# The conv taps' block diagonals made on GpSimd from taps and a fixed pattern, in an eight-core diffusion trunk step

## The chip, the cores and the metric

The program runs on 8 cores of one Trainium2 chip, the same program on each, with other data. Cores 0 to 3 each take four of the prompt's sixteen sequences of 256 tokens, cores 4 to 7 one sample of 1024 tokens each, so that every core works on 1024 tokens by 1024 features. The metric is the device time of the slowest core in microseconds (us), and the median over the runs.

Engine names are those of the profile: PE (TensorE, matmuls), DVE (VectorE), ACT (ScalarE), POOL (GpSimd), SP (SyncE, which only issues DMAs here).

## What is computed

Two layers, cut to what matters here:

```
def _layer(x, mod, s0, ...):
    h = _rms_norm(x, g_norm1) * (1.0 + sc1) + sh1
    proj = h @ w_in                      # conv pair a, gMLP pair uv, pooling p, retention r
    ya = _conformer_conv(a, ...)         # gate, depthwise conv over 31 taps, norm, silu, @ pw
    yb = _chunk_gmlp(uv, gmlp_ws, gmlp_b)
    yc = _multiscale_pool(p, pool_w, pool_scale)   # window means of 2, 4, 8, 16, minus p
    yd, s_new = _retention(r, ...)       # q, k, v, masked scores, a running state
    x = x + ga1 * (concat([ya, yb, yc, yd]) @ w_out)
    h = _rms_norm(x, g_norm2) * (1.0 + sc2) + sh2
    gt, up = split(h @ w_ffn_in)
    x = x + ga2 * ((silu(gt) * up) @ w_ffn_out)
```

The depthwise convolution (each of 256 channels has 31 taps of its own) is done on PE: for each block of 32 channels the stationary operand is a 128 x 32 matrix that holds, in each of four 32 x 32 squares, taps on the diagonal and zeros elsewhere. There are 4 blocks x 34 such matrices for each half `ti` of the channels, 4352 bf16 words a partition, called the chunk `('dg', l, ti)`.

## The kernel before

**Weights.** All weights pass through a ring of four slots in SBUF (`wring`, 4352 bf16 words a partition each) and four more homes that are free at some time (`HOME_Y`, `HOME_SQ`, `HOME_N`). `_chunk_order` is a table written by hand: the order of the chunks and the home of each. POOL walks that table (`pool_load`): it waits until the last reader of the home's previous chunk is done (`chunk_read`), and issues the DMA, which casts float32 to bf16. The order in layer 0 around the change is: `conv` into slot 0, `dg` 0 into slot 1 (before it: the query weights `rq`), `dg` 1 into slot 2 (before it: `pool`), `gu` (the gate and gMLP weights) into slot 3 (before it: `vv`, the value weights), the modulation chunk `ada` 7, then the output projection `wo`.

**POOL's other work.** POOL also computes. `pool_windows(l, ti)` makes the running sums of pooling from the projected `pp` by repeated adds of shifted views between `pA` and `pB` (window 2, 4, and for `ti` 1 also 8 and 16; lines L1515, L1518, L1522, L1525), then mends the edges (L1532, four small ones). `pool_scales` is a part of the first norm (L1496). A dictionary says after which chunk each stands:

```
windows_after = {('dg', 0, 1): (0, 1), ('wo', 0, 1): (0, 0), ('dg', 1, 1): (1, 1), ('ada', 1, 8): (1, 0)}
```

**PE's order** in a layer is fixed by hand: `pe_heads` (queries and keys, L483 with the rotation L489), `pe_pool_proj`, `pe_values` (L537, eight value tiles, with the transposes of the keys of head `c` behind tile `c` for `c` < 4, L528), `pe_conv_proj` (L483, between them the outer products `pe_outer` of the retention state, L555), `pe_attention` (scores L595, conv taps L612 in `pe_taps`, read-out L635), `pe_gated`, `pe_out_proj` (L767), `pe_ffn` (L483, L796). The transposes take their PSUM tile from a ring of two (`turn`), so the transposes of head 2 wait until DVE has read head 0; so do the outer products with DVE's state steps:

```
pT = turn.take(e, 'tp', l, h).bitcast(BF16)
```

**DVE's order** after the heads of layer 0: `dve_decay` (L1167, eight products of `dmaskT` with a table, both in SBUF; L1170), `dve_mod_fin` (L1111, L1113), then `dve_keys_queries`: four reads of the transposed keys (L1208, from PSUM), four scalings of the queries (L1213, from SBUF), then `dve_conv_gate`, with the state steps `dve_state` (L1225, both inputs in SBUF; L1233 and L1235, one in PSUM) between the conv gates (L1256). `dve_pool_diff` (L1241) reads the running sums later, at step 2 of the attention loop for `ti` 1. In layer 1 the decay stands at the end of the feed-forward of layer 0, not here.

Of the kernel before, what the change touches and what calls it, by code (L numbers as in the profile page):

```python
# [8 lines left out]
BF16 = mybir.dt.bfloat16  # L9
ALU = mybir.AluOpType  # L10
# [10 lines left out]
NTAP = (8, 9, 9, 8)  # L21
# [112 lines left out]
def _spbf_layout():  # L134
    off = {}
    cur = 0

    def add(name, n):
        nonlocal cur
        off[name] = (cur, n)  # L140
        cur += n
    add('conv_pw', 1024)
    add('wsT', 1024)
    add('pool_bd', 512)
    add('ident', 128)
    add('Pm', 128)
    return off, cur


# [3 lines left out]
class Ring:  # L153
# [25 lines left out]
    def of(self, *key):  # L179
# [1 line left out]


CHUNK_KINDS = (('ada', 24, 4096), ('rk', 2, 4096), ('rq', 2, 4096), ('pool', 2, 2048), ('vv', 2, 4096), ('conv', 2, 4096),
               ('dg', 4, 4352), ('gu', 2, 4096), ('wo', 4, 4096), ('ffi', 22, 4096), ('ffo', 16, 2816))


def _chunk_order():
# [49 lines left out]
def _emit(counts, final):  # L237
    nc = bass.Bass("TRN2", target_bir_lowering=False)
    dram_in = lambda n, s: nc.dram_tensor(n, s, F32, kind="ExternalInput").ap()
# [2 lines left out]
    d_bf = dram_in("spbf", [128, NB])  # L242
    d_rope = dram_in("rope", [128, 160])
    d_row = dram_in("crow", [128, 1024])
    d_s0 = dram_in("s0", [128, 2, 256])
    d_w = {kind: dram_in("w_" + kind, [n, 128, words]) for kind, n, words in CHUNK_KINDS}
    words_of = {kind: words for kind, _, words in CHUNK_KINDS}
# [3 lines left out]
    with contextlib.ExitStack() as st:  # L251
        prog = Prog(nc, st, counts, final)
# [104 lines left out]
        homes = [wring[:, i, :] for i in range(NSLOT)]  # L357
# [3 lines left out]
        big = Ring(prog, "big", ps[0:3])  # L361
# [73 lines left out]
        def w_here(name):  # L435

            i = chunk_no[name]
            return slot_in[slot_of[i]].sem, slot_in[slot_of[i]].at(i)
# [161 lines left out]
        def pe_taps(e, l, ti, f):  # L600

            if f == 0:
                e.wait_ge(*w_here(('dg', l, ti)))
                e.wait_ge(h_edge.sem, h_edge.at(l, ti, 1))
            if f % 2 == 0:
                big.take(e, 'conv', l, ti, f // 2)
            pst = big.of('conv', l, ti, f // 2)
            dg = wview(('dg', l, ti))
            for d in range(NTAP[f]):
                x = 4 + TAP0[f] + d  # L610
                for b in range(4):
                    ins = e.matmul(pst[b * 32:(b + 1) * 32, f % 2 * 256:(f % 2 + 1) * 256].rearrange("p (s t) -> p s t", s=4),  # L612
                                   lhsT=dg[:, b, sum(NTAP[:f]) + d, :], rhs=hcp[:, 4 * ti + b, :, x:x + 64], start=(d == 0),
                                   stop=(d == NTAP[f] - 1), tile_position=(0, b * 32), skip_group_check=True)
            if f % 2:
                ins.then_inc(big.full.mark('conv', l, ti, f // 2), 1)
# [852 lines left out]

        def pool_load(e, i):  # L1470
            name = chunks[i]
            n = words_of[name[0]]
            before = [k for k in range(i) if slot_of[k] == slot_of[i]]
            if name[0] == 'ada' and name[2] >= 10:
                e.wait_ge(big.full.sem, big.full.at('wo', name[1], 1, 7))
            elif before:
                e.wait_ge(*chunk_read(chunks[before[-1]]))
            elif slot_of[i] == HOME_SQ:
                e.wait_ge(solo.full.sem, solo.full.at('stats', 0, 0, 1))
            elif slot_of[i] == HOME_N:  # L1480
                e.wait_ge(h_done.sem, h_done.at(0, 0, 1, 7))
            if name[0] in ('rk', 'rq'):
                for h in range(4):
                    cols = slice(h * 1024, (h + 1) * 1024)
                    e.dma_start(out=homes[slot_of[i]][:, cols], in_=d_w[name[0]][_chunk_row(name)][:, cols], max_dma_last_dim=8192).then_inc(
                        head_in[name[0] == 'rq'][h].mark(name[1]), 16)
                return
            e.dma_start(out=homes[slot_of[i]][:, 0:n], in_=d_w[name[0]][_chunk_row(name)], max_dma_last_dim=8192).then_inc(  # L1488
                slot_in[slot_of[i]].mark(i), 16)
# [44 lines left out]

        @blk.gpsimd
        def gpsimd(e):
            windows_after = {('dg', 0, 1): (0, 1), ('wo', 0, 1): (0, 0), ('dg', 1, 1): (1, 1), ('ada', 1, 8): (1, 0)}
            scales_after = {('ada', 0, 5): 0, ('vv', 1): 1}
            rope_cols = SPBF_OFF['ident'][0]
            for i in range(len(chunks)):  # L1540
                pool_load(e, i)
                if i == 3:
                    e.dma_start(out=sb[:, rope_cols:NB], in_=d_bf[:, rope_cols:NB]).then_inc(rope_in.mark(), 16)
                elif chunks[i] == ('rq', 0):
                    e.dma_start(out=sb[:, 0:rope_cols], in_=d_bf[:, 0:rope_cols]).then_inc(sb_in.mark(), 16)
# [47 lines left out]
def _lay_out_weights(inp):  # L1593

    f32 = np.float32
    ada = np.asarray(inp['w_ada'], f32).reshape(2, 8, 128, 12, 512).transpose(0, 3, 2, 1, 4)
    win = np.asarray(inp['w_in'], f32).reshape(2, 8, 128, 2816).transpose(0, 2, 1, 3)
    ret = win[..., 1280:].reshape(2, 128, 8, 6, 4, 64)
    wo = np.asarray(inp['w_out'], f32).reshape(2, 8, 128, 2, 512).transpose(0, 3, 2, 1, 4)
    ffi = np.asarray(inp['w_ffn_in'], f32).reshape(2, 8, 128, 2, 11, 256).transpose(0, 4, 2, 1, 3, 5)  # L1600
    ffo = np.asarray(inp['w_ffn_out'], f32).reshape(2, 22, 128, 8, 128).transpose(0, 3, 2, 1, 4)
    ada = np.ascontiguousarray(ada).reshape(2, 12, 128, 4096)
    cols = np.asarray(inp['w_ada'], f32).reshape(2, 1024, 12, 4, 128).transpose(0, 2, 4, 3, 1).reshape(2, 12, 128, 4096)
    for l, cc in ROW_MODS[0] + ROW_MODS[1]:
        ada[l, cc] = cols[l, cc]
    dw = np.asarray(inp['conv_dw'], f32).reshape(2, 31, 2, 128)
    dg = np.zeros((2, 2, 4, 32, 4, 34, 32), f32)
    ch = np.arange(32)
    taps = dw.reshape(2, 31, 2, 4, 32)
    for f in range(4):  # L1610
        for d in range(NTAP[f]):
            for g in range(4):
                k = 15 + 4 * (TAP0[f] + d) + g - f
                if 0 <= k < 31:
                    dg[:, :, g, ch, :, sum(NTAP[:f]) + d, ch] = taps[:, k].transpose(3, 0, 1, 2)
    parts = dict(ada=ada, rk=ret[:, :, :, (1, 3)].transpose(0, 1, 4, 2, 3, 5), rq=ret[:, :, :, (0, 2)].transpose(0, 1, 4, 2, 3, 5),
                 pool=win[..., 1024:1280], vv=np.concatenate([win[..., 768:1024], win[..., 2304:2560]], -1), conv=win[..., 0:512], dg=dg,
                 gu=np.concatenate([win[..., 2560:2816], win[..., 512:768]], -1), wo=wo, ffi=ffi, ffo=ffo)
    return {"w_" + kind: np.ascontiguousarray(parts[kind]).reshape(n, 128, words) for kind, n, words in CHUNK_KINDS}


def _host_prepare(inp):
# [46 lines left out]
    def putb(name, arr):  # L1669
        o, n = SPBF_OFF[name]  # L1670
        bfp[:, o:o + n] = arr.reshape(128, n)
# [97 lines left out]
```

## Time and profile before

| what | value |
|---|---|
| median of 3 runs | 836.11 us (835.51 to 837.68) |
| profiled execution, slowest core | 836.23 us |
| its span, first to last instruction (core 4) | 833.6 us |
| spans of the eight cores | 823.1 to 833.6 us |
| PE, DVE, ACT, POOL busy | 754.9, 392.2, 313.0, 129.7 us |

The profiled execution lies 2.6 us above its own span (launch and end), and 0.12 us above the median. A row of a timeline gives start, duration, engine, line, operation, operands and shapes, and in brackets how long the engine sat idle before and what released it; DMA instructions of POOL are the issue alone.

### The profile page before, as it was taken

To read this page: it belongs to the slowest core of one execution; us is meant where nothing else is said; L and a number is where in the kernel's file an instruction comes from. 1 tells how busy PE (TensorE), PEld (TensorE's weight loads), DVE (VectorE), ACT (ScalarE), POOL (GpSimd) and SP (SyncE) were. 2 spreads that over 40 slices of the span, in tenths; PEclk is the share of its full clock that TensorE was granted. 3 is DMA by queue.
4 is the path that set the end of the run, shared out by engine and by line. 5 is a ranking of instruction groups with operands and counts; after the bars stand their busy time and mean duration, and the time that the engine had idled before them with its cause. 6 is when DMAs were issued, how large, how long until landed. Compare 5 with 4: busy or idle time off the path is not lost.

```text
span 833.6 us, 13420 instructions; the slowest of 8 cores (823.1 to 833.6 us)
## 1 busy us (share of the span) xinstructions
PE 754.9 (91%) x4722; PEld 351.5 (42%) x4800; DVE 392.2 (47%) x637; ACT 313.0 (38%) x531; POOL 129.7 (16%) x162
## 2 busy tenths in 40 slices
PE   0278998889899999999999999889999999999994
PEld 0123545434344444444444455534344444444441
DVE  3446465667555555531236565766754111121144
ACT  2255363777811111141235346676921111111211
POOL 1213433000111010011123070310100000001110
PEclk9999999999999999999999999999999999999998
DMA  9999998365979999359997455774974444238893
GB/s 183 167 216 182 166 139 145 55 111 117 148 118 156 157 149 165 63 81 150 149 143 128 79 93 116 118 123 91 136 133 85 75 78 78 43 63 145 142 208 130
DMA packets 33310, 104.73 MB, mean 126 GB/s; under 512 B 2272, under 2 KB 3040, under 8 KB 32736
## 3 DMA queue, kind: packets, MB, share of 16 engines
q0 software_dynamic: 28928, 92.22, 68.1%
q1 hardware_dynamic: 4320, 11.67, 4.4%
q8 instruction: 41, 0.67, 0.3%
q14 instruction: 21, 0.17, 0.1%
HBM read 190.84 MB, written 5.24 MB: 235 GB/s over the span
## 4 chain that ended last, share of the span: by engine, by line
PE 79%; DMA 9%; issue 4%; ACT 4%; DVE 3%; POOL 0%; DVEq 0%; ACTq 0%; SPq 0%; POOLq 0%
PE ps L483 46%; PE ps L796 18%; DMA wring<-w_ada 7%; PE ps L767 4%; PE ps L537 3%; PE ps L612 2%; DMA xT_sb<-xT 2%; DVE ntmp L1153 1%; DVE xT_sb L1385 1%; PE ps L489 1%; DVE xT_sb L1159 1%; PE ps L595 1%; PE ps L635 1%; ACT sqb L835 1%; ACT L1062 1%
## 5 line engine op out<-in xcount | busy, mean ns | idle before, releaser
L483 PE MATMUL ps<-hT,wring 128*128 128x512 bf16 x1938 | 442.6, 383 | 13.9 <-ACT hT L855 3.3
L483 PEld LDWEIGHTS ps<-hT,wring 128*128 128x128 bf16 x1984 | 192.8, 98 | 249.8 <-issue 29.1
L796 PE MATMUL ps<-arena,wring 128*128 128x512 bf16 x688 | 151.4, 379 | 0.8
L1394 DVE TENSOR_TENSOR arena<-ps,arena 128x512 bf16<-128x512 f32 x88 | 60.9, 692 | 170.4 <-PE ps L483 166.2
L1062 ACT ACTIVATE arena<-ps 128x512 f32<-128x512 f32 x88 | 52.5, 597 | 225.7 <-PE ps L483 225.7
L1385 DVE SCALAR_TENSOR_TENSOR xT_sb<-ps,mod,xT_sb 128x512 f32<-128x512 f32 x64 | 48.0, 750 | 129.5 <-PE ps L796 109.9
L796 PEld LDWEIGHTS ps<-arena,wring 128*128 128x128 bf16 x704 | 68.9, 98 | 83.1
L835 ACT ACTIVATE sqb<-xT_sb 128x512 bf16<-128x512 f32 x80 | 46.6, 620 | 124.4 <-DVE xT_sb L1385 110.4
L767 PE MATMUL ps<-yTm,wring 128*128 128x512 bf16 x250 | 56.6, 379 | 1.6 <-DVE ntmp L1281 1.0
L1129 DVE CUSTOM_DVE_ANT_0 yTm<-yTm,arena,sp_sb 128x1024 bf16<-128x1024 bf16 x44 | 54.6, 1278 | 0.0
L1488 POOL DMA_DIRECT2D wring<-w_ffo x32 | 22.8, 714 | 190.0 <-PE ps L796 94.2
L855 ACT ACTIVATE hT<-ntmp,mod 128x512 bf16<-128x512 f32 x54 | 36.7, 713 | 26.9 <-DVE mod L1113 13.6
L1488 POOL DMA_DIRECT2D wring<-w_ffi x22 | 15.8, 716 | 193.1 <-PE ps L483 115.0
L1153 DVE SCALAR_TENSOR_TENSOR ntmp<-xT_sb,modA,rs_n 128x512 f32<-128x512 f32 x54 | 40.8, 796 | 7.2 <-ACT rs_n L847 5.7
L464 PE MATMUL ps<-wring,silu_c 128*32 128x128 bf16 x288 | 7.4, 261 | 37.8 <-DMA wring<-w_ada 37.8
L767 PEld LDWEIGHTS ps<-yTm,wring 128*128 128x128 bf16 x256 | 24.9, 98 | 31.3 <-issue 1.5
L1191 DVE TENSOR_TENSOR arena<-ps,arena 128x512 bf16<-128x512 f32 x32 | 22.0, 689 | 24.1 <-PE ps L483 22.4
L883 ACT ACTIVATE arena<-ps 128x512 bf16<-128x512 f32 x32 | 19.0, 593 | 32.8 <-PE ps L489 31.4
L537 PE MATMUL ps<-wring,hT 128*128 128x512 bf16 x123 | 28.7, 379 | 0.5 <-ACT arena L902 0.2
L1323 DVE TENSOR_TENSOR arena<-ps,dmaskT 128x512 bf16<-128x512 f32 x32 | 20.6, 685 | 17.9 <-PE ps L595 17.8
L1143 DVE TENSOR_TENSOR sqb<-sqb 128x512 bf16<-128x512 bf16 x40 | 16.1, 420 | 20.9 <-ACT sqb L835 20.9
L464 PEld LDWEIGHTS ps<-wring,silu_c 128*32 128x32 bf16 x288 | 5.6, 115 | 40.7 <-issue 40.5
(150 smaller groups left out, 576.0 us busy)
## 6 DMA issues: line engine op xcount, KB each, us to landing
wring<-w_ffi POOLq DMA_DIRECT2D x22, 1024.0 KB, 10.6
wring<-w_ffo POOLq DMA_DIRECT2D x32, 704.0 KB, 8.4
yTm<-w_ada POOLq DMA_DIRECT2D x13, 1024.0 KB, 11.8
wring<-w_ada POOLq DMA_DIRECT2D x9, 1024.0 KB, 12.5
wring<-w_dg POOLq DMA_DIRECT2D x4, 1088.0 KB, 14.5
xT_sb<-xT SPq DMA_DIRECT2D x4, 1024.0 KB, 13.3
wring<-w_wo POOLq DMA_DIRECT2D x4, 1024.0 KB, 11.8
yT<-xT_sb SPq DMA_DIRECT2D x16, 256.0 KB, 3.9
```

Source lines behind the costliest of these rows:

```text
L483: ins = e.matmul(pst[:], lhsT=wv_kt(kt), rhs=hT[:, kt, HS[half]], start=(kt == 0), stop=(kt == 7))
L537: ins = e.matmul(pst[:], lhsT=hT[:, kt, c * 128:(c + 1) * 128], rhs=wv[:, kt, :], start=(kt == 0), stop=(kt == 7))
L767: ins = e.matmul(pst[:], lhsT=wv[ct // 4][:, kt, (ct % 4) * 128:(ct % 4 + 1) * 128], rhs=yT[:, kt, HS[half]], start=(kt == 0), stop=(kt == 7))
L796: ins = e.matmul(pst[:], lhsT=wv[:, j, :], rhs=act[:, j, HS[half]], start=(j == 0), stop=(j == 21))
L835: e.activation(out=sqb[:, kt, :], in_=xT[:, half, kt, :], func=AF.Square).then_inc(sq_done.mark(l, w, half, kt), 1)
L855: e.activation(out=hT[:, kt, HS[half]], in_=ntmp[:, kt % 4, :], func=AF.Identity, bias=mod_l[l][:, 24 * w + kt:24 * w + kt + 1], scale=mod ...
L1062: e.activation(out=sgt[:, n % 2, :], in_=big.of('G', l, j, half)[:], func=AF.Silu).then_inc(big.by_act.mark('G', l, j, half), 1)
L1129: ins = e.tensor_tensor_reduce(out=wv[:, q, :], in0=wv[:, q, :], in1=silu_row, scale=1.0, scalar=spc('b_fm', 48 * l + cc * 4 + q), op0=ALU ...
L1153: e.scalar_tensor_tensor(out=ntmp[:, kt % 4, :], in0=xT[:, half, kt, :], scalar=modA_l[l][:, 8 * w + kt:8 * w + kt + 1], in1=rs_n[:, half, ...
L1385: e.scalar_tensor_tensor(out=xT[:, half, ct, :], in0=pst[:], scalar=mod_l[l][:, gate + ct:gate + ct + 1], in1=xT[:, half, ct, :], op0=ALU. ...
L1394: e.tensor_tensor(out=act[:, j, HS[half]], in0=big.of('Up', l, j, half)[:], in1=sgt[:, n % 2, :], op=ALU.mult).then_inc(big.by_dve.mark('U ...
L1488: e.dma_start(out=homes[slot_of[i]][:, 0:n], in_=d_w[name[0]][_chunk_row(name)], max_dma_last_dim=8192).then_inc(slot_in[slot_of[i]].mark( ...
```

## The change

The `dg` chunks are no longer loaded. The host gives a small array `taps` (128 x 272 float32 a layer), which holds each partition's taps, and a fixed 32-column pattern `same` (four identity matrices stacked), which rides at the end of an existing load. For each `dg` chunk POOL now runs one `tensor_tensor` of 128 x 4352 in bf16 into the ring slot: the taps, each repeated over 32 columns, times the pattern, repeated 136 times. It stands where the DMA issue stood, behind the same wait for the slot, and signals `dg_made`, for which PE's taps now wait. The taps are loaded into the start of `pB` behind the issue of `('pool', 0)` in layer 0 and of `('vv', 1)` in layer 1. And the running sums of `ti` 1 move from behind `dg` 1 to behind the issue of `gu`.

```
         def pool_load(e, i):
...
+            if name[0] == 'dg':
+                _, l, ti = name
+                e.wait_ge(taps_in.sem, taps_in.at(l))
+                e.wait_ge(rope_in.sem, rope_in.at())
+                e.tensor_tensor(out=homes[slot_of[i]].rearrange("p (k c) -> p k c", c=32),
+                                in0=taps_sb[:, ti, :].unsqueeze(2).to_broadcast([128, 136, 32]),
+                                in1=same.unsqueeze(1).to_broadcast([128, 136, 32]), op=ALU.mult).then_inc(dg_made.mark(l, ti), 1)
+                return
...
-            windows_after = {('dg', 0, 1): (0, 1), ('wo', 0, 1): (0, 0), ('dg', 1, 1): (1, 1), ('ada', 1, 8): (1, 0)}
+            windows_after = {('gu', 0): (0, 1), ('wo', 0, 1): (0, 0), ('gu', 1): (1, 1), ('ada', 1, 8): (1, 0)}
...
+                elif chunks[i] in (('pool', 0), ('vv', 1)):
+                    l = chunks[i][1]
+                    if l:
+                        e.wait_ge(big.full.sem, big.full.at('ffo', 0, 1, 7))
+                    e.dma_start(out=pB[:, 0, 0:136].bitcast(BF16), in_=d_taps[l]).then_inc(taps_in.mark(l), 16)
...
         def pe_taps(e, l, ti, f):
             if f == 0:
-                e.wait_ge(*w_here(('dg', l, ti)))
+                e.wait_ge(dg_made.sem, dg_made.at(l, ti))
```

The row of POOL's program in layer 0 before, from the load of `conv` to that of the first `wo` (lines of the kernel before; L1502 and L1504 are the pads between segments ahead of the sums):

```order
L1488 DMA wring<-w_conv 128x2x2048
L1488 DMA wring<-w_dg 128x4x1088 x2
L1502 TENSOR_SCALAR arena<-arena,sp_sb 128x3x8
L1504 TENSOR_SCALAR arena<-arena,sp_sb 128x3x8
L1502 TENSOR_SCALAR arena<-arena,sp_sb 128x3x8
L1504 TENSOR_SCALAR arena<-arena,sp_sb 128x3x8
L1515 TENSOR_TENSOR arena<-arena 128x4x271
L1518 TENSOR_TENSOR arena<-arena 128x4x269
L1522 TENSOR_TENSOR arena<-arena 128x4x265
L1525 TENSOR_TENSOR arena<-arena 128x4x256
L1532 TENSOR_TENSOR arena<-arena,sp_sb 64x4x8 x4
L1488 DMA wring<-w_gu 128x2x2048
```

The same place after (lines of the changed kernel; L1492 is the new product, L1502 the DMA issue, L1516 to L1546 are the pads and sums):

```order
L1502 DMA wring<-w_conv 128x2x2048
L1492 TENSOR_TENSOR wring<-arena,spbf_sb 128x4352 x2
L1502 DMA wring<-w_gu 128x2x2048
L1516 TENSOR_SCALAR arena<-arena,sp_sb 128x3x8
L1518 TENSOR_SCALAR arena<-arena,sp_sb 128x3x8
L1516 TENSOR_SCALAR arena<-arena,sp_sb 128x3x8
L1518 TENSOR_SCALAR arena<-arena,sp_sb 128x3x8
L1529 TENSOR_TENSOR arena<-arena 128x4x271
L1532 TENSOR_TENSOR arena<-arena 128x4x269
L1536 TENSOR_TENSOR arena<-arena 128x4x265
L1539 TENSOR_TENSOR arena<-arena 128x4x256
L1546 TENSOR_TENSOR arena<-arena,sp_sb 64x4x8 x4
```

Two issues have become two products, and the sums, which stood ahead of the issue of `gu`, stand behind it and ahead of `ada` 7. In layer 1 the same piece changes in the same way.

DVE's program has the same rows in both, from the heads' end in layer 0 to the second conv gate (lines of the kernel before, each 6 higher in the changed one):

```order
L1167 TENSOR_TENSOR dmaskT<-dmaskT,sp_sb 128x128 x8
L1170 TENSOR_SCALAR sdec_seg<-sdec,sp_sb 128x4
L1111 STREAM_TRANSPOSE mod_t<-ps 128x128
L1113 TENSOR_TENSOR mod<-mod_t,sp_sb 128x4
L1208 TENSOR_TENSOR arena<-ps,kdec 128x8x128 x4
L1213 TENSOR_TENSOR yTm<-arena,qdec 128x1024 x4
L1111 STREAM_TRANSPOSE mod_t<-ps 128x128
L1113 TENSOR_TENSOR mod<-mod_t,sp_sb 128x4
L1225 TENSOR_TENSOR arena<-arena,sdec 128x256
L1233 TENSOR_TENSOR arena<-arena,ps 128x256
L1225 TENSOR_TENSOR arena<-arena,sdec 128x256
L1235 TENSOR_TENSOR yTm<-arena,ps 128x256
```

Nothing has moved in it; what stands on POOL beside it is other work than before.

## Rows read from the trace of the kernel before

**Rows 1.** The page: the chain that ended last, shares of the span by engine.

```profile
PE 79%; DMA 9%; issue 4%; ACT 4%; DVE 3%; POOL 0%; DVEq 0%; ACTq 0%; SPq 0%; POOLq 0%
```

**Rows 2.** Timeline of POOL, layer 0, from `dg` 0 to `wo` 0.

```profile
86.42 0.76 POOL L1488 DMA_DIRECT2D wring<-w_dg  x1 [7.72 <-PE ps L483]
93.75 0.74 POOL L1488 DMA_DIRECT2D wring<-w_dg  x1 [6.58 <-PE ps L483]
...
110.69 0.78 POOL L1488 DMA_DIRECT2D wring<-w_gu  x1 [1.25 <-PE ps L537]
127.79 0.71 POOL L1488 DMA_DIRECT2D wring<-w_wo  x1 [15.60 <-PE ps L483]
```

**Rows 3.** POOL's elementwise work: groups (busy us, mean ns), and L1532's min/median/max ns.

```profile
L1496 POOL TENSOR_TENSOR ntmp<-xT_sb,rs_n 128x512 f32<-128x512 f32 x10 | 13.7, 1397 | 25.0 <-ACT rs_n L847 23.5 <-ACT hT L855 1.5
L1515 POOL TENSOR_TENSOR arena<-arena 128x1084 f32<-128x1084 f32 x4 | 8.0, 1988 | 4.2 <-DVE yTm L1241 3.9
L1525 POOL TENSOR_TENSOR arena<-arena 128x1024 f32<-128x1024 f32 x2 | 4.7, 2346 | 0.3
L1532 POOL TENSOR_TENSOR arena<-arena,sp_sb x16: 237/1036/1229, 104.8 to 529.4; 64x32 f32<-64x32 f32 x16
```

**Rows 4.** Timeline of DVE, layer 0, from the heads' end to the state steps.

```profile
87.25 1.69 DVE L1167 TENSOR_TENSOR dmaskT<-dmaskT,sp_sb 128x128 f32<-128x128 f32 x8
93.96 0.32 DVE L1111 STREAM_TRANSPOSE mod_t<-ps 128x128 f32<-128x128 f32 x1 [4.88 <-PE ps L464]
94.38 0.16 DVE L1113 TENSOR_TENSOR mod<-mod_t,sp_sb 128x4 f32<-128x4 f32 x1
96.16 1.23 DVE L1208 TENSOR_TENSOR arena<-ps,kdec 128x1024 bf16<-128x1024 bf16 x1 [1.61 <-PE ps L528]
112.88 0.42 DVE L1225 TENSOR_TENSOR arena<-arena,sdec 128x256 f32<-128x256 f32 x1
116.75 0.42 DVE L1235 TENSOR_TENSOR yTm<-arena,ps 128x256 f32<-128x256 f32 x1
```

**Rows 5.** Timeline, layer 1: the first query scaling, and POOL's sum beside it.

```profile
490.01 2.83 DVE L1213 TENSOR_TENSOR yTm<-arena,qdec 128x1024 bf16<-128x1024 bf16 x1
489.41 2.34 POOL L1525 TENSOR_TENSOR arena<-arena 128x1024 f32<-128x1024 f32 x1
```

**Rows 6.** PE, layer 0: timeline, and a stage of 149 to 152 us (granted clock before DMA).

```profile
99.78 0.61 PE L528 MATMUL ps<-spbf_sb,arena 128*128 128x128 bf16 x8
...
118.19 0.44 PE L555 MATMUL ps<-arena 128*64 128x64 bf16 x16
...
131.44 1.67 PE L483 MATMUL ps<-hT,wring 128*128 128x512 bf16 x7 [0.27 <-ACT arena L936]
...
139.43 1.07 PE L612 MATMUL ps<-arena,wring 128*32 128x256 bf16 x30 [1.65 <-issue]
...
148.04 0.93 PE L464 MATMUL ps<-ntmp,silu_c 128*32 128x128 bf16 x25 [4.41 <-issue]
149.30 2.60 PE L483 MATMUL ps<-hT,wring 128*128 128x512 bf16 x7 [0.33 <-issue]
...
149.00:152.00 3.00, 2.70 (x13) 1.04 (x15) 2.72 (x4) 0.00 (x0) 0.00 (x0) 0.64 0.99 123
```

**Rows 7.** Timelines of layer 1: POOL's first `dg` issue, DVE's query scalings, PE's third outer product.

```profile
473.49 0.76 POOL L1488 DMA_DIRECT2D wring<-w_dg  x1 [7.41 <-PE ps L483]
490.01 6.39 DVE L1213 TENSOR_TENSOR yTm<-arena,qdec 128x1024 bf16<-128x1024 bf16 x4
499.78 0.44 PE L555 MATMUL ps<-arena 128*64 128x64 bf16 x16
```

**Rows 8.** DMA issues of 127 to 129 us, of 136 to 137 us, and of 86 to 87 us: KB, us to landing.

```profile
wring<-w_wo POOLq DMA_DIRECT2D x1, 1024.0 KB, 11.4
wring<-w_wo POOLq DMA_DIRECT2D x1, 1024.0 KB, 11.9
wring<-w_dg POOLq DMA_DIRECT2D x1, 1088.0 KB, 20.5
```

More of the change, by code:

```diff
@@ L146, in _spbf_layout @@
     add('Pm', 128)
+    add('same', 32)
     return off, cur
@@ L183 @@
 CHUNK_KINDS = (('ada', 24, 4096), ('rk', 2, 4096), ('rq', 2, 4096), ('pool', 2, 2048), ('vv', 2, 4096), ('conv', 2, 4096),
-               ('dg', 4, 4352), ('gu', 2, 4096), ('wo', 4, 4096), ('ffi', 22, 4096), ('ffo', 16, 2816))
+               ('gu', 2, 4096), ('wo', 4, 4096), ('ffi', 22, 4096), ('ffo', 16, 2816))
 def _chunk_order():
@@ L244, in _emit @@
     d_row = dram_in("crow", [128, 1024])
+    d_taps = dram_in("taps", [2, 128, 272])
     d_s0 = dram_in("s0", [128, 2, 256])
@@ L298, in _emit @@
         Pm = SB('Pm')
+        same = SB('same')
         edge_tab = SP('pool_edge').rearrange("p (t s a b) -> p t s a b", t=2, s=4, a=2)
@@ L311, in _emit @@
         pB = A.alloc(F32, [128, 4, 272])
+        taps_sb = pB[:, 0, 0:136].bitcast(BF16).rearrange("p (t k) -> p t k", t=2)
         Sbuf = A.alloc(F32, [128, 3, 256])
@@ L377, in _emit @@
         s0_in = Sig(prog, "s0_in", 16)
+        taps_in = Sig(prog, "taps_in", 16)
         row_in = Sig(prog, "row_in", 16)
@@ L426, in _emit @@
         pool_step = Sig(prog, "pool_step")
+        dg_made = Sig(prog, "dg_made")
         chunks = [name for name, _ in _chunk_order()]
@@ L1471, in pool_load @@
             name = chunks[i]
-            n = words_of[name[0]]
+            n = words_of.get(name[0])
             before = [k for k in range(i) if slot_of[k] == slot_of[i]]
@@ L1606, in _lay_out_weights @@
     dw = np.asarray(inp['conv_dw'], f32).reshape(2, 31, 2, 128)
-    dg = np.zeros((2, 2, 4, 32, 4, 34, 32), f32)
-    ch = np.arange(32)
+    tap_of = np.zeros((2, 2, 4, 32, 4, 34), f32)
     taps = dw.reshape(2, 31, 2, 4, 32)
@@ L1614, in _lay_out_weights @@
                 if 0 <= k < 31:
-                    dg[:, :, g, ch, :, sum(NTAP[:f]) + d, ch] = taps[:, k].transpose(3, 0, 1, 2)
+                    tap_of[:, :, g, :, :, sum(NTAP[:f]) + d] = taps[:, k].transpose(0, 1, 3, 2)
     parts = dict(ada=ada, rk=ret[:, :, :, (1, 3)].transpose(0, 1, 4, 2, 3, 5), rq=ret[:, :, :, (0, 2)].transpose(0, 1, 4, 2, 3, 5),
-                 pool=win[..., 1024:1280], vv=np.concatenate([win[..., 768:1024], win[..., 2304:2560]], -1), conv=win[..., 0:512], dg=dg,
+                 pool=win[..., 1024:1280], vv=np.concatenate([win[..., 768:1024], win[..., 2304:2560]], -1), conv=win[..., 0:512],
                  gu=np.concatenate([win[..., 2560:2816], win[..., 512:768]], -1), wo=wo, ffi=ffi, ffo=ffo)
-    return {"w_" + kind: np.ascontiguousarray(parts[kind]).reshape(n, 128, words) for kind, n, words in CHUNK_KINDS}
+    laid = {"w_" + kind: np.ascontiguousarray(parts[kind]).reshape(n, 128, words) for kind, n, words in CHUNK_KINDS}
+    laid["taps"] = np.ascontiguousarray(tap_of.reshape(2, 2, 128, 136).transpose(0, 2, 1, 3)).reshape(2, 128, 272)
+    return laid
 def _host_prepare(inp):
@@ L1689, in _host_prepare @@
     putb('Pm', Pm)
+    putb('same', np.tile(np.eye(32, dtype=f32), (4, 1)))
     nf = 16
```

## The prediction

> **What bounds the kernel now.** I read the page first, then PE's waits in the two stretches that the change touches, then the timelines of POOL, DVE and PE there. The chain that ends last is 79% PE and 0% POOL [rows 1]: PE's program in its fixed order sets the time, and POOL matters only where its work makes PE wait. So each edit is asked one thing: does it make PE wait, directly or through DVE, which PE waits for through its rings of PSUM tiles? The `dg` loads themselves are hidden: issued at 86.42 and 93.75 us [rows 2], the first lands 20.5 us later [rows 8], at 106.9 us, and its taps are wanted only in the attention loop, behind the fourth outer product at 118.19 us [rows 6]. Removing them takes nothing from PE's path.
>
> **The price of a product, G.** No row shows a bf16 operation on POOL, nor one with repeated operands. The nearest are its float32 operations with two SBUF inputs [rows 3]: 32 elements in 237 ns at the least, 1084 in 1988 ns, 1024 in 2346 ns. From these come two rates: (1988 - 237) / 1052 = 1.66 ns an element, and (2346 - 237) / 992 = 2.13 ns. For 4352 elements that is 237 + 4320 x 1.66 = 7.4 us, or 237 + 4320 x 2.13 = 9.4 us. L1525, the slower one, reads and writes at aligned offsets, as the product does, so I take G = 9.4 us. Above: the product runs over 136 short rows. L1532 has four rows in its 237 ns, so a row costs at most 59 ns less its eight elements (8 x 1.66 = 13 ns), 46 ns; half of that on 136 rows, 3.1 us, gives 12.5 us, all of it 15.7 us. Below: if two bf16 are handled for the price of one float32, 237 + 2160 x 1.66 = 3.8 us.
>
> **What a long POOL operation does to DVE.** This is where I see the cost. In layer 1 the first query scaling is issued at 490.01 us and takes 2.83 us; POOL's L1525 runs from 489.41 to 491.75 [rows 5]. 490.01 + 2.83 = 492.84 is 1.09 us behind POOL's end, about the time of an undisturbed one: four take 6.39 us together [rows 7], so the other three 1.19 each. DVE waited for the whole POOL operation. The same goes the other way: L1532 needs 237 ns alone, but 1036 at the median [rows 3], beside these scalings. L1208, which reads PSUM, is not held up: 1.23 us. So a DVE operation with both inputs in SBUF and a POOL operation exclude each other for their full length, and each lets one of the other's through at its end.
>
> The Trainium skill says the same in "SBUF — State Buffer", under who interferes with whom: a DVE instruction with two SBUF inputs contends with a GpSimd instruction that reads SBUF, and the loser is blocked for the whole instruction. The trace agrees: 2.83 us in place of about 1.2. The sum would be the same by either; the rule speaks against this change, because its products are several times longer than any POOL operation of before.
>
> **Layer 0, the products.** The first starts at 86.42, when slot 1 is free, and ends at 95.8. DVE comes to its eight L1167 at 87.25 [rows 4], both inputs in SBUF: the first waits until 95.8. It slips in between the products (0.2 us), then the second product runs from 96.0 to 105.5 (its slot was free at 93.75). The other seven L1167 (7/8 of 1.69 = 1.5 us), L1170 (0.2, an estimate from the length of an L1167), L1111 and L1113 (94.54 - 93.96 = 0.6) and the first L1208 (1.23) follow: it ends at 109.0. The transposes of head 2 wait for that one, and stood at 99.78 [rows 6]. PE waits 109.0 - 99.8 = 9.2 us, and everything behind it on PE moves by that; as a formula, 2G - 9.6 for G above 7.3. Queued behind DVE's waiting instruction are the key reads, the query scalings and the state steps; after the stall DVE has 10 us of PE's value tiles for 3 key reads (3.5 us) and 4 scalings (4.8 us) with no POOL operation beside them, since `gu` waits for the last value tile. So no second wait there.
>
> **PE's clock.** After the stall of 4.41 us seven L483 took 2.60 us [rows 6] at a granted clock of 0.64 of full, where seven at full clock take 1.67 [rows 6]: 0.9 us more. A stall of 9 us should bring at least that: +0.9.
>
> **The moved sums.** Before, they ran beside the value tiles and met only the query scalings. Now they start behind the issue of `gu` (110.69 + 0.78 [rows 2], all moved by the stall) and run beside the conv projections, where DVE has eight L1225. Step by step in layer 0: pads until 112.9, L1225 of 112.88 goes first, L1515 until 115.3; the next L1225 slips in at about 115.3; L1518 to 117.7; the L1225 of step 3 waits for it, so L1235 ends at 118.6 in place of 117.17 [rows 4]; PE's fourth outer product, at 118.19 [rows 6], waits 0.5 us. The later ones fall where PE's tiles have more slack. In layer 1 the distances are the same (third outer product 499.78 [rows 7]): +0.5 in each layer, 1.0 in all; at worst every big sum holds one L1225 for its whole 2 us and PE loses 2 in each layer; at best nothing.
>
> **Layer 1, the products.** No L1167 here. They run from 473.5 [rows 7] to 482.9 and on to 492.3, and hold up only the query scalings, which then end at 492.3 + 4 x 1.19 = 497.1 in place of 496.4; the next is wanted at 498. Nothing, while G is below 9.8; above it every us of G costs 2 more, up to PE's third outer product at 499.78.
>
> **Loads.** The sums now delay `ada` 7 from 111.5, right behind `gu`, to about 124.5 (moved by the stall), ahead of `wo` 0 at 127.79 [rows 2]. PE reads it near 143, so it is in time, but the `wo` loads queue behind it. And PE's two stalls of 1.65 and 4.41 us in mid-run, where no semaphore is waited for, end at 139.43 and 148.04 [rows 6], just when the two `wo` loads land: 127.79 + 11.4 = 139.2, and 136.12 + 11.9 = 148.0 [rows 8]. I read them as instructions that come behind those loads. With `ada` 7 in front the first lands 0 to 3 us later: +1.5, from 0 to 3. The taps' loads (136 KB a layer) are issued where POOL waits anyway, and land long before 86 and 473.
>
> **Sum** against the profiled execution's 836.2 us (0.1 above the median): 9.2 + 0.9 + 1.0 + 0 + 1.5 = 12.6, so 848.8. The same with G = 7.4: 5.2 + 0.9 + 1.0 + 1.5 = 8.6, so 845. With G = 12.5: 15.4 in layer 0, 5.4 in layer 1, and 3.4 as above: 24, so 860.
>
> The Trainium skill, "GPSIMD Engine Reference", section on performance versus the Vector engine, gives about 2.6 cycles an element at 1.2 GHz for this kind of operation; as an estimate that is 9.4 us for a product, and the same page's roughly 102 cycles for each small read command would add 11.6 us over 136 rows. No row shows the latter; L1532's four rows in 237 ns speak against it.
>
> **Rivals.** (1) *The products are quick*, G below 5.5: the first ends before 92, L1167 and the rest are done by 94, and the second, from 93.75, holds L1113 only until 99; PE waits under 1 us. Then only the small terms stand: 0 to 2.5 us, time 836 to 838. For it: bf16 halves the bytes. Against it: the rates of rows 3 look like a cost by element. Chance 8%. (2) *The rows are dear*, G above 12.5: both layers wait, 860 or more. For it: 136 short rows. Against it: L1532. Chance 11%. (3) *Faster*: G is below 5 and, with 2.2 MB less to move into SBUF before 114 us, the `wo` loads and the instructions behind them come sooner, so that the two stalls of 6.06 us go: about 830 to 833. It decides only if both hold; against it, the `dg` loads have long landed when the stalls come. Chance 4%. (4) *DVE isn't held up by L1167's kind*, since rows show it only for L1213 and L1532: then L1213 alone waits, 1 to 3 us, 837 to 841. L1167 has both inputs in SBUF as L1213 has. Chance 6%. The forecast, G from 7 to 12.5 with exclusion: 71%, its own range 843 to 860.
>
> **How the numbers follow.** The predicted time is 848.8, that of the likeliest case. The range leaves out the faster and the quick cases (12%) and about 8% above: 838 to 860. 0.3% is 2.5 us, about what a measurement of this kernel can tell from no change. Faster: 4%. Within: the quick case and a little of case 4, 10%. Slower: 86%.
>
> **What would show it.** Right: products of 9 to 10 us on POOL at 86.4 and about 96; a first L1167 (now L1173) that lasts as long as the first product; the transposes of head 2 in layer 0 near 109 with an idle of about 9 us before them, released by DVE; nothing alike in layer 1. Wrong: products of 4 or of 15 us; L1167 with its old 0.29 us beside a running product; PE's wait for `dg_made` at the taps.

## The result, and the profile after

The changed kernel takes 847.87 us (median of 4 executions) against 835.81 for the kernel before on the same chip: ratio 1.0135, 95% interval 1.0112 to 1.0158, about 11 us slower by the ratio (12 by the medians). The profiled execution took 847.37 us, its slowest core 844.3. One of the four executions, a few in the runs below and five of the six of e4 (its profiled one too) had some cores at a lower clock, and they are left out of the ratios and e4 out of the table below.

The page of the changed kernel, where the chain now has DVE's table products in it:

```profile
span 844.3 us, 13509 instructions; the slowest of 8 cores (836.1 to 844.3 us)
...
PE 76%; DMA 12%; issue 5%; DVE 4%; ACT 3%; POOL 0%; DVEq 0%; ACTq 0%; POOLq 0%
PE ps L489 44%; PE ps L802 18%; DMA wring<-w_ada 7%; DMA yTm<-w_ada 5%; PE ps L773 4%; PE ps L543 3%; PE ps L618 2%; DVE dmaskT L1173 1%; DVE xT_sb L1391 1%; DVE ntmp L1159 1%; PE ps L470 1%; PE ps L641 1%; DVE xT_sb L1165 1%; PE ps L478 1%
```

Every line of the changed kernel stands a few lower than before: L1167 is L1173, L1208 is L1214, L1213 is L1219, the sums are L1529 to L1546, L528 is L534, L612 is L618. POOL in layer 0, to be set beside [rows 2]:

```profile
86.85 14.98 POOL L1492 TENSOR_TENSOR wring<-arena,spbf_sb 128x4352 bf16<-128x4352 bf16 x2 [9.31 <-PE ps L489]
117.71 0.76 POOL L1502 DMA_DIRECT2D wring<-w_gu  x1 [15.88 <-PE ps L543]
...
130.06 0.78 POOL L1502 DMA_DIRECT2D ntmp<-w_ada  x1
134.94 0.71 POOL L1502 DMA_DIRECT2D wring<-w_wo  x1 [4.10 <-PE ps L489]
```

The two products take 7.49 us each, back to back. The instructions of both lines by duration (min/median/max ns), which answers to [rows 3] and to the first row of [rows 4]:

```profile
L1492 POOL TENSOR_TENSOR wring<-arena,spbf_sb x4: 7477/7482/7527, 86.9 to 489.8; 128x4352 bf16<-128x4352 bf16 x4
L1173 DVE TENSOR_TENSOR dmaskT<-dmaskT,sp_sb x16: 277/292/7572, 88.0 to 375.6; 128x128 f32<-128x128 f32 x16
```

A table product of 0.29 us lasts up to 7.57. DVE's timeline there, against [rows 4]:

```profile
87.95 15.24 DVE L1173 TENSOR_TENSOR dmaskT<-dmaskT,sp_sb 128x128 f32<-128x128 f32 x8
103.11 0.22 DVE L1176 TENSOR_SCALAR sdec_seg<-sdec,sp_sb 128x4 f32<-128x4 f32 x1
...
103.76 3.48 DVE L1214 TENSOR_TENSOR arena<-ps,kdec 128x1024 bf16<-128x1024 bf16 x3
```

The eight took 1.69 us together before and take 15.24 now: the first lasts 6.53 us and ends as the first product does, at 94.3 to 94.5; the second lasts 7.57 us, and the other six follow when the second product has ended, at 101.8. So PE, against the first row of [rows 6]:

```profile
98.76 1.89 PE L543 MATMUL ps<-wring,hT 128*128 128x512 bf16 x8
105.13 0.69 PE L534 MATMUL ps<-spbf_sb,arena 128*128 128x128 bf16 x8 [4.48 <-DVE arena L1214]
105.61 3.53 PE L543 MATMUL ps<-wring,hT 128*128 128x512 bf16 x8
```

A stall of 4.48 us on this core (4.31 to 4.48 on the eight), released by the first key read, and behind it a value tile that takes 3.53 us where the one before took 1.89. The stages of 99 to 105 and 105 to 110 us (PE, PEld, DVE, ACT, POOL busy, granted clock, DMA share, GB/s) say why, the third row being the second stretch on core 3:

```profile
99.00:105.00 6.00, 1.65 (x8) 0.56 (x6) 5.90 (x12) 0.77 (x2) 2.83 (x1) 1.00 0.18 37
105.00:110.00 5.00, 4.87 (x27) 2.47 (x28) 2.54 (x3) 0.60 (x1) 0.00 (x0) 0.66 0.00 0
...
105.00:110.00 5.00, 5.00 (x25) 2.80 (x24) 2.10 (x2) 0.58 (x1) 0.00 (x0) 0.50 0.00 0
```

After 4.5 us of idling the granted clock is 0.66 on the mean of the next 5 us, a part of them at the lower of its two levels (1.2 and 2.4 GHz); on core 3 it is 0.50, the lower level, all through. So the slowest core loses less here than most: its value stage is 6.3 us longer than the mean before, that of core 3 7.2.

PE's stalls in the midst of the conv taps, against the fourth and fifth rows of [rows 6] (L464 is L470 here), then the landings of `ada` 7 (issued at 130.06 us) and of the two `wo` loads (134.94 and 147.67), against [rows 8]:

```profile
143.51 1.68 PE L618 MATMUL ps<-arena,wring 128*32 128x256 bf16 x25 [2.81 <-issue]
150.58 1.07 PE L618 MATMUL ps<-arena,wring 128*32 128x256 bf16 x30 [1.47 <-issue]
157.00 0.93 PE L470 MATMUL ps<-ntmp,silu_c 128*32 128x128 bf16 x25 [2.22 <-issue]
```

```profile
ntmp<-w_ada POOLq DMA_DIRECT2D x1, 1024.0 KB, 13.2
wring<-w_wo POOLq DMA_DIRECT2D x1, 1024.0 KB, 15.2
wring<-w_wo POOLq DMA_DIRECT2D x1, 1024.0 KB, 9.9
```

So the three loads land at 143.3, 150.1 and 157.6 us, and the three stalls end at 143.5, 150.6 and 157.0.

**A table by stages.** Cores differ by 8 to 12 us in span within one execution, so the slowest core's span hides small terms. Below, each stage is the mean over the eight cores of the time between the first matmuls of two of PE's functions, each read from the traces: values (`pe_values`), outer (`pe_outer`; from here to the taps run the conv projections), taps (`pe_taps`), gate (`pe_gate`). The kernels of the experiments stand beside; e1 to e3 ran on one chip, e5 to e8 on another.

| stage, us | before | after | e1 | e2 | e3 | e5 | e6 | e7 | e8 |
|---|---|---|---|---|---|---|---|---|---|
| start to values, layer 0 | 92.9 | 94.1 | 92.4 | 92.4 | 92.5 | 93.2 | 93.3 | 93.2 | 93.1 |
| values to outer, layer 0 | 18.1 | 25.1 | 21.9 | 18.0 | 18.1 | 18.0 | 25.3 | 18.1 | 18.1 |
| outer to taps, layer 0 | 15.4 | 15.5 | 15.5 | 15.5 | 17.0 | 15.4 | 15.4 | 16.1 | 15.4 |
| taps to gate, layer 0 | 31.9 | 34.8 | 33.4 | 34.0 | 33.1 | 32.3 | 32.1 | 31.3 | 32.0 |
| values to outer, layer 1 | 17.4 | 17.4 | 17.4 | 17.4 | 17.4 | 17.4 | 17.4 | 17.4 | 17.4 |
| outer to taps, layer 1 | 15.4 | 15.5 | 15.5 | 15.5 | 15.5 | 15.5 | 20.8 | 15.5 | 15.4 |
| taps to gate, layer 1 | 29.0 | 28.9 | 28.8 | 29.1 | 28.9 | 29.0 | 29.1 | 29.0 | 29.6 |
| mean span | 828.6 | 840.8 | 833.3 | 830.5 | 832.2 | 829.7 | 843.2 | 829.2 | 829.0 |

Of the 12.2 us between before and after, 7.0 lie in the value stage of layer 0 and 2.9 in its taps-to-gate stage; 0.1 a layer in the conv projections, where the moved sums run; 1.2 ahead of the values, which the experiments with the same start don't repeat (on one chip e1 and e2 start the values at 92.4, e3 with the loads at 92.5; on the other e6 and e7 at 93.3 and 93.2, e5 and e8 at 93.2 and 93.1); the rest in small pieces.

### The profile page after: what moved, and what is told of

The parts are those of the page before. It is cut to its first block, busy times and chain, and to the rows that moved or that the text cites. A ratio compares the mean times of both kernels' runs of the same rounds, so it can differ in the third digit from the quotient of the medians.

```text
span 844.3 us, 13509 instructions; the slowest of 8 cores (836.1 to 844.3 us)
## 1 busy us (share of the span) xinstructions
PE 762.7 (90%) x4800; PEld 351.8 (42%) x4800; DVE 408.3 (48%) x637; ACT 313.1 (37%) x531; POOL 150.9 (18%) x164
## 4 chain that ended last, share of the span: by engine, by line
PE 76%; DMA 12%; issue 5%; DVE 4%; ACT 3%; POOL 0%; DVEq 0%; ACTq 0%; POOLq 0%
PE ps L489 44%; PE ps L802 18%; DMA wring<-w_ada 7%; DMA yTm<-w_ada 5%; PE ps L773 4%; PE ps L543 3%; PE ps L618 2%; DVE dmaskT L1173 1%; DVE xT_sb L1391 1%; DVE ntmp L1159 1%; PE ps L470 1%; PE ps L641 1%; DVE xT_sb L1165 1%; PE ps L478 1%; PE ps L601 1%
## 5 line engine op out<-in xcount | busy, mean ns | idle before, releaser
L1502 POOL DMA_DIRECT2D wring<-w_ffo x32 | 22.8, 714 | 189.7 <-PE ps L802 98.6
L1502 POOL DMA_DIRECT2D wring<-w_ffi x22 | 15.8, 716 | 194.7 <-PE ps L489 92.6
L470 PE MATMUL ps<-wring,silu_c 128*32 128x128 bf16 x288 | 7.8, 270 | 39.8 <-DMA wring<-w_ada 39.6
L773 PEld LDWEIGHTS ps<-yTm,wring 128*128 128x128 bf16 x256 | 24.9, 98 | 31.3 <-issue 1.5
L1492 POOL TENSOR_TENSOR wring<-arena,spbf_sb 128x4352 bf16<-128x4352 bf16 x4 | 29.9, 7492 | 16.1 <-PE ps L489 16.0
L543 PE MATMUL ps<-wring,hT 128*128 128x512 bf16 x128 | 31.1, 394 | 0.0
L889 ACT ACTIVATE arena<-ps 128x512 bf16<-128x512 f32 x32 | 19.0, 593 | 32.2 <-PE ps L495 32.1
L1149 DVE TENSOR_TENSOR sqb<-sqb 128x512 bf16<-128x512 bf16 x40 | 16.1, 420 | 21.3 <-ACT sqb L841 21.3
## 6 DMA issues: line engine op xcount, KB each, us to landing
yTm<-w_ada POOLq DMA_DIRECT2D x13, 1024.0 KB, 11.6
wring<-w_ada POOLq DMA_DIRECT2D x9, 1024.0 KB, 11.6
```

The lines of the kernel that those rows point to most:

```text
L543: ins = e.matmul(pst[:], lhsT=hT[:, kt, c * 128:(c + 1) * 128], rhs=wv[:, kt, :], start=(kt == 0), stop=(kt == 7))
L773: ins = e.matmul(pst[:], lhsT=wv[ct // 4][:, kt, (ct % 4) * 128:(ct % 4 + 1) * 128], rhs=yT[:, kt, HS[half]], start=(kt == 0), stop=(kt == 7))
```

## The experiments

### e1: the decay tables out of the products' way

```
             if l == 0:
-                dve_decay(e, 0)                  # end of dve_heads
...
             if l == 0:
                 dve_mod_fin(e, 0, 6)
+                dve_decay(e, 0)                  # end of dve_keys_queries
```

> The changed kernel with one thing moved on DVE: the eight products of the decay tables (and the small scaling behind them) of layer 0 stand behind the query scalings, no longer behind the heads. In the trace of the changed kernel PE's value stage of layer 0 is 7.1 us longer than before, on every core (vals, start of first to start of last: 23 in place of 16). Theory (any DVE operation with two SBUF inputs waits for POOL's whole product): the small addition of the modulation (L1119 there) now meets the second product, which ends at 101.9, so the first key read ends near 103.2 in place of 105.0, and PE's stall of 4.5 to 5.5 us shrinks by about 1.8 only: about 846. Rival (the eight table products alone are what is held up): the stall goes, 840 to 841.

Measured: ratio to the kernel before 1.0092 (1.0075 to 1.0109), median 841.61 against 833.8 on that chip: 7.7 us over, 3.6 less than the change by the ratios. The value stage shrinks by 3.2 of its 7.0 us. DVE's timeline on core 0:

```profile
92.71 0.32 DVE L1117 STREAM_TRANSPOSE mod_t<-ps 128x128 f32<-128x128 f32 x1 [6.62 <-PE ps L470]
93.13 6.72 DVE L1119 TENSOR_TENSOR mod<-mod_t,sp_sb 128x4 f32<-128x4 f32 x1
99.77 3.47 DVE L1212 TENSOR_TENSOR arena<-ps,kdec 128x1024 bf16<-128x1024 bf16 x3
```

With the eight gone, an addition of four elements a partition, 0.16 us of work, waits 6.7 us in their place. The gain in time lies between the theory's 1.8 and the rival's 7, nearer to the theory; the row decides, and for the theory. PE's stall shrinks by 2.0 us, to 2.4 on every core, where I had put 1.8; the other 1.2 of the stage is clock: the time that it loses beyond the stall is 1.4 us on the mean of the cores, in place of 2.6.

### e2: the modulation's addition too

```
         def dve_keys_queries(e, l):
-            if l == 0:
-                dve_mod_fin(e, 0, 5)
...                                               # the four key reads
+            if l == 0:
+                dve_mod_fin(e, 0, 5)
             for h in range(4):
                 e.tensor_tensor(out=qd[h]...
```

> The same, and the modulation's transpose and addition of chunk 5 also moved, behind the four key reads. Now nothing with two SBUF inputs stands on DVE ahead of the key reads. Theory: the value stage of layer 0 is back to 16.1 us on every core, clock loss included, so 7.1 us are gained: 840.8, and what is left over the kernel before (5 us) lies elsewhere (start, and PE's mid-run stalls in the attention stage). Rival (PE's stall comes from the load queue or from PE's late clock, not from DVE's order): 845 to 848.

Measured: 1.0025 (1.0014 to 1.0036), 2.1 us over the kernel before. The value stage is 18.0 us, that of the kernel before, with both products running beside it. POOL and DVE on core 0:

```profile
84.88 14.93 POOL L1491 TENSOR_TENSOR wring<-arena,spbf_sb 128x4352 bf16<-128x4352 bf16 x2 [8.45 <-PE ps L489]
```

```profile
94.88 1.23 DVE L1210 TENSOR_TENSOR arena<-ps,kdec 128x1024 bf16<-128x1024 bf16 x1 [8.81 <-PE ps L534]
97.06 1.23 DVE L1210 TENSOR_TENSOR arena<-ps,kdec 128x1024 bf16<-128x1024 bf16 x1 [0.95 <-PE ps L534]
99.23 1.22 DVE L1210 TENSOR_TENSOR arena<-ps,kdec 128x1024 bf16<-128x1024 bf16 x1 [0.95 <-PE ps L534]
```

The key reads, with one input in PSUM, take their 1.23 us beside a product that runs until 99.8. Two calls moved in DVE's order take back 9 of 11 us. The time is some 3 us lower than I had expected: of the mean span 1.7 us lie in the start, which the changed kernel alone has longer, and 0.7 in taps to gate, which is still 34.0 against 31.9 before.

### e8: the same order on DVE, with the loads

> The kernel before with only DVE's order changed (decay tables behind the query scalings, modulation of chunk 5 behind the key reads), loads kept: the control for the two kernels with that order. Expected the same as the kernel before, ratio 1.000 within 0.15%; if it is faster by itself, the products cost more than the comparison of the others says.

Measured: 1.0010 (0.9990 to 1.0029), median 836.43 against 835.34. The order by itself moves nothing that can be measured, so e2's gain is the wait that it removes.

### e4: each product in four pieces

```
+                for b in range(4):
+                    ks = slice(b * 34, (b + 1) * 34)
+                    ins = e.tensor_tensor(out=...[:, ks, :], in0=taps_sb[:, ti, ks]..., in1=same..., op=ALU.mult)
```

> The changed kernel with each product cut into four of 128 x 1088, written one after the other, eight in all of about 1.9 us. Theory (each side lets one operation of the other through at its end, and DVE has eight table products): each table product gets through behind one piece, so the last comes only near the end of the eighth piece, and the time is that of the changed kernel, 847 to 848.5, with table products that last about 2 us each. Rival (only the length of a single POOL operation hurts): DVE gets through early, PE's stall falls to 2 us or less, 841 to 843.

Measured: 844.21 us in a single execution, so there is no interval, and of the time can only be said that it is about 10 us over the kernel before. The value stage is 25.2 us on the mean of the cores, from 24.1 to 26.0, as in the changed kernel (25.6 and 24.1 on cores 2 and 3, whose mean granted clock of 0.985 and 0.986 is that of the other kernels), and PE's stall 4.40 to 4.42 us on all eight. POOL and DVE on core 5, then DVE's line by duration:

```profile
83.66 16.13 POOL L1494 TENSOR_TENSOR wring<-arena,spbf_sb 128x1088 bf16<-128x1088 bf16 x8 [8.35 <-PE ps L489]
...
84.76 15.18 DVE L1173 TENSOR_TENSOR dmaskT<-dmaskT,sp_sb 128x128 f32<-128x128 f32 x8
```

```profile
L1173 DVE TENSOR_TENSOR dmaskT<-dmaskT,sp_sb x16: 291/672/2097, 84.8 to 368.8; 128x128 f32<-128x128 f32 x16
```

Eight pieces of 2.0 us, eight table products, and 15.18 us for them in place of 15.24: now each waits up to 2.1 us for one piece, and the sum is the same. The two engines take turns, one operation each. I take from it that cutting helps only where DVE has fewer operations waiting than POOL has pieces; no run shows that case.

### e5: products in layer 1 alone

The `dg` branch of `pool_load` and the wait on `dg_made` hold for `l` 1 alone; layer 0 loads as before, with its sums in their old place.

> Products in layer 1 alone; layer 0 loads its diagonals and keeps its sums where they were in the kernel before. In layer 1 nothing with two SBUF inputs stands on DVE beside the products of 7.5 us but the query scalings, and they come after these have ended. Theory (the cost is DVE's wait in layer 0, and the layer 0 loads' new order): ratio to the kernel before 1.000 (within 0.15%), every stage of the table as before. Rival (a product costs wherever it stands, by POOL's queue or by its port): some 3 to 6 us more, in the value stage of layer 1.

Measured: 0.9999 (0.9979 to 1.0020). In layer 1 the products cost nothing, and save nothing: 2.2 MB less to load is worth no time that shows.

### e3: the moved sums alone

```
-            windows_after = {('dg', 0, 1): (0, 1), ..., ('dg', 1, 1): (1, 1), ...}     # kernel before, loads kept
+            windows_after = {('gu', 0): (0, 1), ..., ('gu', 1): (1, 1), ...}
```

> The kernel before, loads of the diagonals kept, with the pooling sums of ti 1 moved behind the issue of gu as in the change: the moved sums alone. In the changed kernel's trace the conv projections are only 0.1 us longer a layer, but taps to gate in layer 0 is 2.7 us longer on the mean of the cores. Theory A (the late load of ada 7 pushes the wo loads, and PE's mid-run stalls end with these): conv projections +0.1 a layer, taps to gate in layer 0 +1 to +3, in all 837.5 to 839. Theory B (those stalls are scatter, or come from the product): 836 to 836.5.

Measured: 1.0041 (1.0025 to 1.0057), 3.4 us over the kernel before. Taps to gate is 33.1, 1.2 more, as theory A has it; but the conv projections of layer 0 take 17.0 in place of 15.4, which neither theory had. DVE and POOL at that place:

```profile
112.81 2.27 DVE L1225 TENSOR_TENSOR arena<-arena,sdec 128x256 f32<-128x256 f32 x1
115.18 0.42 DVE L1235 TENSOR_TENSOR yTm<-arena,ps 128x256 f32<-128x256 f32 x1
```

```profile
112.32 0.33 POOL L1504 TENSOR_SCALAR arena<-arena,sp_sb 128x24 f32<-128x24 f32 x1
112.80 1.99 POOL L1515 TENSOR_TENSOR arena<-arena 128x1084 f32<-128x1084 f32 x1
```

The first big sum starts 10 ns ahead of DVE's state step, and that one waits 1.85 us; PE's third outer product then idles 1.49 us. It is so on seven of the eight cores (10 to 20 ns ahead). On core 2 the rows stand 10 ns apart in the same order (112.56 and 112.57 us), and yet the step takes 0.43 us, the sum 2.28, and nothing idles: so close together either can win. In the changed kernel the state step came 50 ns first and lost nothing:

```profile
119.90 0.42 DVE L1231 TENSOR_TENSOR arena<-arena,sdec 128x256 f32<-128x256 f32 x1
120.43 0.42 DVE L1241 TENSOR_TENSOR yTm<-arena,ps 128x256 f32<-128x256 f32 x1
```

```profile
119.47 0.33 POOL L1518 TENSOR_SCALAR arena<-arena,sp_sb 128x24 f32<-128x24 f32 x1
119.95 2.22 POOL L1529 TENSOR_TENSOR arena<-arena 128x1084 f32<-128x1084 f32 x1
```

The sum takes 2.22 us in place of 1.99: here it was POOL that waited. So the place of the sums costs the conv projections between 0.1 and 1.6 us by some 60 ns of phase (sum 10 ns ahead, or 50 ns behind).

### e6: the products, with the sums in their old place

```
-            windows_after = {('gu', 0): (0, 1), ..., ('gu', 1): (1, 1), ...}           # changed kernel
+            windows_after = {('dg', 0, 1): (0, 1), ..., ('dg', 1, 1): (1, 1), ...}
```

> The changed kernel with the sums of ti 1 back in their old place, behind the second product and ahead of the issue of gu, so that ada 7 follows gu at once. Theory: value stage of layer 0 still 25.1 (products), conv projections 15.4, taps to gate back from 34.8 to near 31.9, since ada 7 no longer stands in front of the wo loads: 8 to 9 us over the kernel before in place of 11.3. Rival (the longer taps stage comes of the products): 11 over.

Measured: 1.0173 (1.0139 to 1.0208), 14.5 us over, more than either had it, though the interval overlaps that of the change; the stages decide. In layer 0 it goes as the theory says: taps to gate back at 32.1, values 25.3, conv projections 15.4. But in layer 1 the conv projections take 20.8 in place of 15.5. There, on DVE, POOL and PE of core 5:

```profile
499.33 11.41 DVE L1219 TENSOR_TENSOR yTm<-arena,qdec 128x1024 bf16<-128x1024 bf16 x4
```

```profile
482.13 15.02 POOL L1492 TENSOR_TENSOR wring<-arena,spbf_sb 128x4352 bf16<-128x4352 bf16 x2 [6.72 <-PE ps L489]
...
500.70 2.77 POOL L1532 TENSOR_TENSOR arena<-arena 128x1076 f32<-128x1076 f32 x1
503.62 2.76 POOL L1536 TENSOR_TENSOR arena<-arena 128x1060 f32<-128x1060 f32 x1
506.52 3.14 POOL L1539 TENSOR_TENSOR arena<-arena 128x1024 f32<-128x1024 f32 x1
```

```profile
512.93 0.64 PE L561 MATMUL ps<-arena 128*64 128x64 bf16 x16 [3.75 <-DVE yTm L1241]
```

The products push the sums onto the four query scalings, which take turns with them: 11.41 us in place of 4.62, and PE waits 3.75. So the move of the sums is not a small side of the change: given the products, it saves 5.3 us in layer 1 and costs 2.7 in layer 0.

### e7: both remedies

The order on DVE of e2, and in layer 0 the sums behind the issue of `ada` 7:

```
+            windows_after = {('ada', 0, 7): (0, 1), ('wo', 0, 1): (0, 0), ('gu', 1): (1, 1), ('ada', 1, 8): (1, 0)}
```

> The kernel with decay and modulation moved behind on DVE, and in layer 0 the sums of ti 1 behind the issue of ada 7, so that the loads are issued as early as before and only the products and the place of the sums differ. Theory: value stage 18.0 as measured with the moved operations, taps to gate 31.9 in place of 34.0, in all the time of the kernel before, ratio 1.000 within 0.2%; faster than it only if 2.2 MB less to load in layer 0 is worth something. Rival (PE's mid-run stalls have nothing to do with where ada 7 stands): ratio 1.0025, as without the move.

Measured: 1.0017 (1.0001 to 1.0033), within 0.3% of the kernel before. Values 18.1, taps to gate 31.3 in place of e2's 34.0: where `ada` 7 stands was worth 2.7 us of that stage. The whole time shows less of it: the two ratios lie 0.7 us apart, within their intervals. The conv projections of layer 0 take 16.1, and not by the wait of e3: here PE's fourth outer product idles 0.70 us (0.69 to 0.71 on every core), behind a state step held for 1.42 us by a sum. That is the wait that the prediction had put at 0.5. e7 beats the changed kernel and not the one before; no kernel here does.

What the late `ada` 7 does to PE, first e2, core 0, then e7, its slowest core, in PE's timeline:

```profile
133.88 0.95 PE L618 MATMUL ps<-arena,wring 128*32 128x256 bf16 x25 [1.47 <-issue]
141.47 1.78 PE L618 MATMUL ps<-arena,wring 128*32 128x256 bf16 x30 [3.08 <-issue]
148.98 0.56 PE L470 MATMUL ps<-ntmp,silu_c 128*32 128x128 bf16 x25 [1.77 <-issue]
```

```profile
139.57 1.07 PE L618 MATMUL ps<-arena,wring 128*32 128x256 bf16 x30 [1.92 <-issue]
147.64 0.93 PE L470 MATMUL ps<-ntmp,silu_c 128*32 128x128 bf16 x25 [3.86 <-issue]
```

With `ada` 7 behind the sums a third mid-run stall appears, ahead of the last 25 of a run of taps. It is there on all eight cores of the changed kernel (0.34 to 2.81 us) and on none of the kernel before, of e6 or of e7. The late `ada` 7 alone doesn't always bring it: in e3, with the loads kept, it is there on two cores of eight, and taps to gate is 1.2 us longer, not 2.9.

## Why the prediction was right, and where it missed

The sign, the place and the mechanism came as forecast. That the time came so close (848.8 against 847.87; 847.37 for its own profiled execution) is luck: stall and clock were forecast 3.1 us too long on the mean of the cores and the moved sums 0.8, and against that the loads cost 1.4 more than forecast, the start of the traced execution gave 1.2, and some 0.9 lie in small pieces elsewhere. With the measured G the prediction's own sum gives 845.

- **The price of a product, G**: forecast 9.4, measured 7.49 us. The step that failed was the choice between the two rates of [rows 3] by the alignment of the operands. The other one, 1.66 ns an element, gives 7.4. Rows of 32 cost nothing that shows: between 34 rows (2.00 us) and 136 (7.48) an element costs 1.68 ns, in bf16 and with repeated operands, as in the long float32 rows. The estimate from "GPSIMD Engine Reference" of the Trainium skill (2.6 cycles, 9.4 us) missed by as much, and the 11.6 us that were worked out from its cost of small read commands did not appear.
- **PE's stall in layer 0**: forecast 9.2 by the formula 2G - 9.6. With the measured G the formula gives 5.4; the rows say 4.3 to 4.5 on the eight cores. On the slowest the rest is in three small terms: the products ran back to back (0.2), what followed them took 3.3 in place of 3.5, and PE came to the transposes 13.8 us behind the start of the first product in place of 13.4. That DVE's first L1167 waits until the first product ends, the second one until the second ends, and that the first key read releases PE, all stand in the trace; e1, e2 and e8 show that it is DVE's order that makes PE wait, and e4 that the turns are by operation. "SBUF — State Buffer" of the Trainium skill, under who interferes with whom, has the loser blocked for the whole instruction; e1's trace agrees down to an operation of four elements, 6.72 us in place of 0.16.
- **The clock**: forecast 0.9, measured 1.6 (3.53 - 1.89) in one value tile of the slowest core. On the mean of the cores the value stage is 7.0 us longer and the stall is 4.4 of it, so that the lower clock behind the stall costs 2.6: the time at the lower level was undersized almost three times.
- **The moved sums**: forecast 0.5 a layer, measured 0.1. The forecast had the right turn for the first state step and one wait too dear; The same sums cost 1.6 where the first starts 60 ns earlier against the state step (e3), and 0.7 where it starts 1 us later (e7).
- **Layer 1**: forecast nothing for the products while G is below 9.8; the stages are equal, and e5 confirms it. I costed the moved sums as a loss alone; that leaving them would have cost 5.3 (e6) I had not seen.
- **The loads**: forecast 1.5, from 0 to 3, measured 2.9. The cause, `ada` 7 late and ahead of the `wo` loads, is shown by e6 and e7, which put it back, with the sums in two different places, and have the stage back at 32.1 and 31.3. The reading behind it, that PE's mid-run stalls end when a load lands, is borne out: the 15 of the kernel before, of the two kinds in [rows 6] and on eight cores (0.28 to 4.41 us), end within 1.4 us of the landing of a `wo` load, 12 of them within 0.3; the 22 of the changed kernel end within 1.4 us of the landing of `ada` 7 or of a `wo` load, 15 of them within 0.5. The prediction had only the two stalls move; in the trace a third one ends at the landing of `ada` 7, which now comes 7.7 us behind the first taps on the mean of the cores, and came 0.9 us behind them before. That what comes late are PE's instructions is likely but not shown: on the slowest core the queue that the profile calls q8 instruction moves a packet in the half microseconds from 140.5, 148.0 and 154.5, 2 to 3 us ahead of each restart, and no run changes that queue apart.

The rivals: the products are not quick, not dear, nothing became faster, and L1167 is held up as L1213 is.

## What to carry to other kernels

Before work is put on GpSimd, look at what VectorE does at that time with both inputs in SBUF, and at who waits behind it in VectorE's order: a GpSimd operation of 7.5 us turned an addition of 0.16 us into one of 6.7, and TensorE stood still for it. The remedy was to put those few instructions behind the ones that TensorE waits for; cutting each GpSimd operation into four did nothing against eight waiting operations of VectorE, as the engines take turns by operation. And a load that is hidden costs nothing: taking 2.2 MB a layer off the queues gained no time, while issuing one load 12 us later made the stage in which it landed 1.2 (e3) to 2.9 us longer.

## What the runs showed beyond that

- GpSimd's price for a two-input product or sum went by element, not by byte: 4352 bf16 elements in 7.48 us (1.72 ns each), 1088 in 2.00, and 1084 float32 in 1.99. Why 1024 float32 elements (L1525) took 2.35 stays open.
- Which of the two engines waits is settled by some 10 ns: a state step that came 10 to 20 ns late waited 1.85 us on seven cores and not at all on the eighth (e3), and one that came 50 ns early waited for nothing (the changed kernel).
- Behind a stall of 4.5 us the granted clock was 0.66 on the mean of 5 us on one core and 0.50 on another, and a value tile took 3.53 us in place of 1.89; on the mean of the cores that cost 2.6 us, more than half of the stall itself.
- Stalls of PE in the midst of a run of matmuls, for which no semaphore is waited, ended when a load of 1 MB landed: 27 of 37 in the two kernels within 0.5 us, all within 1.4.
